# Moving ScalarE's partial-sum copies and two of VectorE's gate sums within the first Strassen pair of a pass

## The edit

On ScalarE, the first Strassen pair of a pass gets a function of its own, in which the partial-sum copies stand among the plain group's high parts and ahead of the output weights' high halves; the loops begin with the second period. On VectorE, every period takes the first two gate sums before the low half of the first output weight, and the third sum after it.

```diff
-            def plain_hidden_hi(e):
-                for n in range(4):
+            def plain_hidden_hi(e, part):
+                for n in part:
                     act.wait_ge(psum_free, e + n + 1)
                     act.activation(plain_quarter(hid2_hi, n), plain_quarter(prod2, n), ACT.Copy).then_inc(hid2_hi_done, 1)
...
+                def first_period(number, group, e, tiles=()):
+                    sq = strassen_pair(2 * group, number)
+                    copy_step(At(sq), At(e), 0)
+                    plain_hidden_hi(e - E_PLAIN, (0, 1))
+                    copy_step(At(sq), At(e), 1)
+                    copy_step(At(sq), At(e), 2)
+                    plain_hidden_hi(e - E_PLAIN, (2, 3))
+                    for j in range(2):
+                        out_hi(act, At(group - 1), number, j)
+                    rest_of_period(number, At(group), At(e), tiles)
+
                 def period(number, group, e, tiles=()):
-                    q = group.times(2)
-                    sq, e1 = strassen_pair(q, number), e + E_PAIR + E_OUT
+                    sq = strassen_pair(group.times(2), number)
                     out_hi(act, group - 1, number, 0)
                     copy_step(sq, e, 0)
                     out_hi(act, group - 1, number, 1)
                     copy_step(sq, e, 1)
                     copy_step(sq, e, 2)
+                    rest_of_period(number, group, e, tiles)
+
+                def rest_of_period(number, group, e, tiles):
+                    q = group.times(2)
+                    sq, e1 = strassen_pair(q, number), e + E_PAIR + E_OUT
...
-                    plain_hidden_hi(e + 4)
+                    first_period(number, group + PLAIN, e + E_HEAD, () if t else (0, 1))
...
-                        for i in range(LOOP):
+                        for i in range(1, LOOP):
...
-                        with act.Fori(0, LOOP) as i:
-                            period(number, At(group + PLAIN, 1, i), At(e + E_HEAD, E_PERIOD, i))
+                        with act.Fori(0, LOOP - 1) as i:
+                            period(number, At(group + PLAIN + 1, 1, i), At(e + E_HEAD + E_PERIOD, E_PERIOD, i))
...
-            def gate_part(group, number, e):
-                sgroup = group - PLAIN * (number + 1)
-                quarters(sgroup.times(2), e, gate2)
-                gate_products(group, sgroup, e)
...
                 def period(t, number, group, e):
                     q = group.times(2)
+                    sgroup = group - PLAIN * (number + 1)
+                    quarters(sgroup.times(2), e, gate2, (0, 1))
                     out_lo(dve, group - 1, 0)
-                    gate_part(group, number, e)
+                    quarters(sgroup.times(2), e, gate2, (2,))
+                    gate_products(group, sgroup, e)
                     out_lo(dve, group - 1, 1)
```

More of the change, by code:

```diff
@@ L1290, in ffn @@
                         difference_hi(number, operand)
-                    plain_hidden_hi(e + 4)
+                    first_period(number, group + PLAIN, e + E_HEAD, () if t else (0, 1))
                     if t == 0:
-                        for i in range(LOOP):
-                            period(number, At(group + PLAIN + i), At(e + E_HEAD + E_PERIOD * i), (0, 1) if i == 0 else
-                                   (i + 1,) if i + 1 < KD else ())
-                    else:
-                        with act.Fori(0, LOOP) as i:
-                            period(number, At(group + PLAIN, 1, i), At(e + E_HEAD, E_PERIOD, i))
+                        for i in range(1, LOOP):
+                            period(number, At(group + PLAIN + i), At(e + E_HEAD + E_PERIOD * i), (i + 1,) if i + 1 < KD else ())
+                    else:
+                        with act.Fori(0, LOOP - 1) as i:
+                            period(number, At(group + PLAIN + 1, 1, i), At(e + E_HEAD + E_PERIOD, E_PERIOD, i))
                     last, el = group + FF_GROUPS - 1, e + E_LAST
```

## The program it belongs to

```python
def swiglu_ffn(x, g, w_in, w_out):
    h = rms_norm(x, g)
    gate, up = jnp.split(h @ w_in, 2, axis=-1)      # 1024 -> 2 x 2816
    return (jax.nn.silu(gate) * up) @ w_out          # 2816 -> 1024

x = x + 0.5 * swiglu_ffn(x, *ffn1)
...
x = x + 0.5 * swiglu_ffn(x, *ffn2)
```

## The kernel as it stood

| | |
|---|---|
| time, median of 3 runs | 2529.18 us (2527.26 to 2530.02) |
| profiled execution: its time, its span | 2529.47 us, 2527.7 us |
| TensorE busy (matmuls) | 2484.9 us, 98% |
| VectorE busy | 1685.2 us, 67% |
| ScalarE busy | 1086.1 us, 43% |
| GpSimd busy | 781.1 us, 31% |
| mean granted clock of TensorE | 0.995 |

### Its profile

How to read it: one execution, slowest core, us unless ns; L and a number is a source line. 1 busy time by engine, 2 the same in 40 slices (tenths; PEclk the granted TensorE clock), 3 DMA queues, 4 the chain that set the end, 5 groups by cost and what they waited for, 6 DMA issues and landing times.

```text
span 2527.7 us, 46849 instructions
## 1 busy us (share of the span) xinstructions
PE 2484.9 (98%) x17978; PEld 2348.9 (93%) x17978; DVE 1685.2 (67%) x3117; ACT 1086.1 (43%) x2080; POOL 781.1 (31%) x628
## 2 busy tenths in 40 slices
PE   8999999999999999999999999999999999999999
PEld 8999999999998788888789989899999999999999
DVE  7777778777778776555443434587777887767774
ACT  5444444444345675556411111254444344444541
POOL 1555532545434000111100000135555135554320
PEclk9999999999999999999999999999999999999999
DMA  5222222222224111222121111123222222223212
GB/s 184 101 89 96 101 98 73 98 101 92 92 77 150 46 57 35 78 69 66 45 95 45 42 37 47 60 75 101 92 101 101 84 76 101 101 93 108 77 34 96
DMA packets 62137, 209.41 MB, mean 83 GB/s; under 512 B 8000, under 2 KB 10856, under 8 KB 61824
## 3 DMA queue, kind: packets, MB, share of 16 engines
q1 hardware_dynamic: 61696, 206.64, 23.7%
q10 hardware_dynamic: 256, 0.08, 0.0%
HBM read 192.11 MB, written 16.15 MB: 82 GB/s over the span
## 4 chain that ended last, share of the span: by engine, by line
PE 89%; DVE 7%; ACT 1%; issue 1%; DMA 1%; SPq 0%; DVEq 0%; ACTq 0%
PE psum L711 69%; PE psum L957 7%; PE psum L1121 5%; PE psum L987 2%; PE psum L1030 2%; PE psum L1006 2%; DVE h_lo L1556 1%; PE psum L1048 1%; DVE gate_lo L628 1%; ACT probs L1403 1%; DMA gate_raw<-w_units 1%; DVE probs L1847 0%; DMA other_raw<-w_units 0%; DVE probs L1876 0%; DVE x L1692 0%
## 5 line engine op out<-in xcount | busy, mean ns | idle before, releaser
L711 PE MATMUL psum<-hid_hi,w_hi 128*128 128x272 f32 (+2 forms) x1536 | 452.2, 294 | 3.1 <-DVE x L1692 1.8
L711 PE MATMUL psum<-hid_lo,w_hi 128*128 128x272 f32 (+2 forms) x1536 | 451.8, 294 | 0.0
L711 PE MATMUL psum<-hid_hi,w_lo 128*128 128x272 f32 (+2 forms) x1536 | 451.3, 294 | 0.0
L711 PE MATMUL psum<-h_hi,gate_hi 128*128 128x272 f32 x1216 | 356.8, 293 | 16.9 <-ACT steps L1210 14.9
L711 PE MATMUL psum<-h_hi,gate_lo 128*128 128x272 f32 x1216 | 355.0, 292 | 0.0
L711 PE MATMUL psum<-h_hi,other_hi 128*128 128x272 f32 x1216 | 352.3, 290 | 2.2 <-DVE prod L1648 1.6
L711 PE MATMUL psum<-h_lo,gate_hi 128*128 128x272 f32 x1216 | 353.4, 291 | 0.0
L711 PE MATMUL psum<-h_hi,other_lo 128*128 128x272 f32 x1216 | 351.5, 289 | 0.0
L711 PE MATMUL psum<-h_lo,other_hi 128*128 128x272 f32 x1216 | 350.3, 288 | 0.0
L1692 DVE SCALAR_TENSOR_TENSOR x<-psum,x 128x272 f32<-128x272 f32 x736 | 289.9, 431 | 49.2 <-PE psum L711 48.4
L2093 POOL TENSOR_TENSOR hid_lo<-prod,hid_hi 128x272 fp32r<-128x272 f32 x160 | 163.7, 1054 | 502.2 <-ACT hid_hi L1229 322.8
(11 more groups left out here) (232 smaller groups left out, 5464.0 us busy)
## 6 DMA issues: line engine op xcount, KB each, us to landing
w_raw<-w_units SPq DMA_DIRECT2D x149, 512.0 KB, 3.3
gate_raw<-w_units SPq DMA_DIRECT2D x88, 512.0 KB, 4.0
other_raw<-w_units SPq DMA_DIRECT2D x88, 512.0 KB, 4.0
x<-x_t SPq DMA_DIRECT2D x16, 272.0 KB, 6.7
x_saved<-x SPq DMA_DIRECT2D x8, 544.0 KB, 6.8
x<-x_saved SPq DMA_DIRECT2D x8, 544.0 KB, 8.4
f_keys<-f_cumulative SPq DMA_DIRECT2D x4, 1024.0 KB, 6.1
y_out<-x SPq DMA_DIRECT2D x7, 544.0 KB, 5.8
```

Of the source, the lines that this page charges most:

```text
L711: mm = pe.matmul(out, w, m, start=first and n == 0, stop=last and n == 2, skip_group_check=onto)
```

## Expected

The prediction took TensorE, busy 98% of the span, to bound the kernel. It summed 13.9 + 8.0 - 1.8 = about 20 us off 2529.2 us, predicting 2510 us, range 2505 to 2517 us.

## On the chip

The edit cost 0.85% of the run time.

The kernel takes 2551.68 us (median of 4 runs, 2547.7 to 2551.99) against 2529.6 us before on the same chip: a ratio of 1.0085, 95% interval 1.0068 to 1.0103. It is slower by about 22 us.

A forecast was written before the change was run, and what follows sets the result against it.

The forecast's parts named there:

- TensorE's waits for ScalarE's partial-sum copies vanish: First Strassen pair of each pass: with the first copy at the head, ScalarE takes it once the product is there; 13.9 us.
- 13.9 us of waits: TensorE's waits for ScalarE's bank copies in the four first pairs: 4.8, 2.7, 3.7 and 2.7 us by pass.
- 8.0 us of low clock: Stretches after the four waits, shorter at full clock by 2.9 + 1.7 + 1.7 + 1.7 us, if idle time lowered the clock.
- 1.8 us of new waits: First pairs, then bounded by VectorE: some 1.4 us of waiting returns in the first pass, about 0.4 us in the third.
- the 1.45 us that the prediction reckoned with: TensorE's time per product in the first pair, used to place its need for the third difference's low half at about 51.9 us.
- ScalarE's high parts end a microsecond later, but ahead of the output products: First pairs: ScalarE's high parts end about a microsecond later, still before the output products.
- they waited for TensorE anyway, so I price that at nothing: VectorE's period: two gate sums now stand before the output weight's low half; they waited for TensorE anyway, cost nothing.
- The way to a slower time that was named: 36 looped periods: output low half some 0.7 us after the pair's end, costing 25 us, about 2534 us; slower chance 0.02.

## Review

### Why the prediction was wrong

The prediction was 2510 us, about 20 us off; the kernel took 2551.7 us, about 22 us more than before. In what follows a first pair is a pass's first Strassen pair, a period is a pair, the output products behind it and a second pair (nine looped periods in each of the four passes), and an output stretch is TensorE's work on the output products of a period.

The main cause: VectorE's operations with both inputs in SBUF and GpSimd's operations take turns, and the change put VectorE's output low half, and in the first periods its gate products too, where GpSimd combines the blocks of the second pair. The last gate product came late in all 36 looped periods, TensorE waited 29.0 us for it, and the output stretches grew by 42.7 us (18.7 in the four first, 24.0 in the 32 later ones). With the whole change kept and GpSimd merely paused for these operations the kernel took 2511.2 us, 0.72% faster than before.

- **TensorE's waits for ScalarE's partial-sum copies vanish: right.** The prediction took 13.9 us of waits and 8.0 us of low clock out of the four first pairs and put 1.8 us of new waits back, about 20 us off. The first pairs went from 64.3 to 44.4 us, 19.9 us; what came back is 2.0 us, 1.6 in the first pass and 0.5 in the third (a product takes 1.51 us at full clock, not the 1.45 us that the prediction reckoned with). With ScalarE's part of the change alone the kernel took 2516.3 us, within the range that was given.
- **ScalarE's high parts end a microsecond later, but ahead of the output products: true, and not enough.** What the shorter pair also changes is whom VectorE meets. Before, GpSimd had finished its combinations when the first pair's gate products came. After, they came together: three products took 4.04 us instead of 1.14, TensorE stopped 2.8 to 2.9 us in each of the four passes (11.4 us), and the low clock that the idle time had caused in the pair came after this stop instead (6.07 us at 0.72 in the first pass, 1.7 us lost). With ScalarE's part alone the first output stretches still grew by 5.1 us; with VectorE's early sums in the first periods added, by 16.8 us, and the kernel was back at the time of before (ratio 0.9996).
- **The step that failed: "they waited for TensorE anyway, so I price that at nothing".** That the early sums wait for TensorE is right, and moving them costs nothing by itself. What moved with them is the output low half. Before the change it took 1.23 us in the 32 later periods, and where it met GpSimd it was GpSimd that waited; now it stands in the middle of GpSimd's combinations, and the third sum and the products stand behind it. It took 1.92 us there on the average and up to 2.33; the products, which met GpSimd's last combination already before the change, took 2.09 us instead of 1.88; and the last one ended 0.88 us later, past the time at which TensorE needs its bank. With VectorE's part alone the 32 later output stretches took 413.4 us, with ScalarE's part alone 388.0 us, with neither 388.7 us: VectorE's part, priced at nothing, cost 24.7 us there, and 13.6 us more in the four first ones (67.0 us against 53.4 with ScalarE's part alone).
- **The way to a slower time that was named was right in size and wrong in place, and the nearness is luck.** It had the output low half itself come 0.7 us late in each period, 25 us in all. The loss in the later periods is 24.0 us, 0.75 us each; but TensorE waits for the bank that the last gate product frees, two output products into the stretch, and the first periods lose almost as much as the pair won.

That it is the meeting and not the order was shown by holding GpSimd until the last gate product was done: with VectorE's order untouched all products took 0.43 us, and the waits for the last one went from 29.0 us to none in the list. Held for all four combinations the kernel still took 2554.4 us, because VectorE then waited 62.3 us for the last of them and its sums into x came late (28.8 us of TensorE's waits); held for the last two, 2511.2 us.

The page "SBUF — State Buffer" of the Trainium skill, section "Who interferes with whom", states this rule: a VectorE instruction with two SBUF inputs contends with a GpSimd instruction that reads SBUF, and the port pair that the two share is an exclusive lock. This case agrees: the low half took 2.33 us when it started behind a GpSimd operation and 1.22 us with GpSimd idle, and sums with one PSUM operand 0.43 to 0.44 us on the average in both.

What stays open: in the kernel with GpSimd paused for its last two combinations the first output stretches still hold 52.5 us against 48.3 us. In the first pass the first two combinations run beside the low half (2.36 us) and the products (1.88 us) there; a run that holds these two as well in the first periods alone was not made.

### What to carry to other kernels

An instruction's time in one place of the schedule is not its time in another: before moving a VectorE operation with two SBUF inputs, look up in the timeline what GpSimd does in the new place, and price the meeting, not the operation. When a stretch gets shorter, check which engines' work now falls together at its end: of the 17.3 us that the first pairs won by ScalarE's part alone 5.1 us were lost right behind them, and of the 19.9 us won by the whole change 18.7 us. And a helper engine off the critical path is worth a pause in front of a short chain on the path, but only for as much of its work as has room later.

### What the runs showed of the hardware

The meeting hurts in whole instructions: three products of 0.43 us took 4.04 us beside GpSimd operations of 1.29 us, about a microsecond extra for each, because between two products GpSimd's next operation got its turn. Which of the two waits, the start decided: a low half that started 0.04 us behind a GpSimd operation took 2.33 us; one that started 0.07 us ahead of one took 1.23 us, and the GpSimd operation took 1.78 us instead of 0.78. A stop of 2.9 us of TensorE was followed by a stretch at half clock (0.72 on the average over the next 6.07 us, with matmuls 0.23 us apart for some 3 us of it and 0.13 us apart otherwise); a stop of 0.7 us was not (1.00).
